# First stage of a hybrid decoder layer: VectorE one head pair behind the projections, chunk products on quarters of the array

## The edit

PE, ACT and DVE each get rounds. In round m DVE works on pair m, while PE turns and multiplies the chunks of pair m - 1 and projects pair m + 1; ACT follows the same order. DVE masks the products of pair m - 1 in two halves inside its own chain of pair m. The projections come in the order k, r, v. The sums are split in two functions that PE calls at different places. The chunk products work per head on 64 rows and 64 columns of the array (a quarter) straight from `ar`; `ar_b`, its copies and its semaphores go. Stretches that only move by an indentation are left out.

```diff
@@ -257,3 +257,2 @@
     ar = a1("ar", [P, 2, 2, SEQ])
-    ar_b = a1("ar_b", [P, 2, 2, SEQ])
     tok = a1("tok", [P, 2, TT, 4, P])
@@ -271,4 +270,5 @@
          "mats_ready", "tok_ready", "bv_ready", "chain"))
-    ar_ready, arb_zero, arb_ready = (sem(s) for s in ("ar_ready", "arb_zero", "arb_ready"))
     store = [sem("store0"), sem("store1")]
+    ORDER = (1, 0, 2)
+    ROUNDS = KD // 2 - 1
     with nc.Block() as block:
@@ -309,4 +309,4 @@
 
-                for t in range(3):
-                    pool.wait_ge(pj_full, m * 3 + t + 1)
+                for n, t in enumerate(ORDER):
+                    pool.wait_ge(pj_full, m * 3 + n + 1)
                     pool.sem_inc(gone_on, 1)
@@ -336,7 +336,7 @@
 
-            def project(m, i, k, t):
+            def project(m, k, n):
 
-                pe.wait_ge(pj_free, m * 3 + t + 1)
+                pe.wait_ge(pj_free, m * 3 + n + 1)
                 for d in range(KD):
-                    mm = nc.tensor.matmul(bank[(3 * k + t) % 2][:, :], w3[:, k, t, d, :], xnT[:, d, :],
+                    mm = nc.tensor.matmul(bank[(3 * k + n) % 2][:, :], w3[:, k, ORDER[n], d, :], xnT[:, d, :],
                                           start=(d == 0), stop=(d == KD - 1))
@@ -351,3 +351,3 @@
 
-            def head_sums(m, k):
+            def key_sums(m, k):
 
@@ -356,2 +356,5 @@
                 nc.tensor.matmul(bank[3][:, :], bones, kk2[:, k, :], start=True, stop=True).then_inc(sb_full, 1)
+
+            def bonus_sums(m, k):
+
                 pe.wait_ge(bon_ready, m + 1)
@@ -360,16 +363,18 @@
 
-            def chunk_products(m, k):
+            def chunk_products(m, k, qq):
 
-                pe.wait_ge(arb_ready, m + 1)
-                for qq in range(2):
-                    for j in range(2):
-                        pe.wait_ge(g_free, m * 4 + 2 * qq + j + 1)
+                pe.wait_ge(turn_ready, m + 1)
+                for h in range(2):
+                    pe.wait_ge(g_free, m * 4 + 2 * qq + h + 1)
                         pe.sem_inc(gone_on, 1)
-                        for c in range(4 * qq + 2 * j, 4 * qq + 2 * j + 2):
-                            cb = slice(64 * (c % 2), 64 * (c % 2) + 64)
-                            t = slice(c * CH, (c + 1) * CH)
-                            dst = bank[4 + j][cb, :].rearrange("p (h n a t) -> p h n a t", h=2, n=2, a=2)
+                for j in range(2):
                             for n, left in enumerate((bet, kap)):
-                                mm = nc.tensor.matmul(dst[:, :, n], left[:, k, t], ar_b[:, :, :, t].rearrange("p a h t -> p h a t"),
-                                                      start=True, stop=True)
+                        for par in range(2):
+                            cb = slice(64 * par, 64 * par + 64)
+                            t = slice((4 * qq + 2 * j + par) * CH, (4 * qq + 2 * j + par + 1) * CH)
+                            for h in range(2):
+                                hb = slice(64 * h, 64 * h + 64)
+                                dst = bank[4 + h][cb, j * 256 + n * P:j * 256 + (n + 1) * P].rearrange("p (a t) -> p a t", a=2)
+                                mm = nc.tensor.matmul(dst, left[hb, k, t], ar[hb, k, :, t], start=True, stop=True)
+                                if j == 1 and n == 1 and par == 1:
                         mm.then_inc(g_full, 1)
@@ -384,26 +389,33 @@
 
-            def step(m, i, k, nxt, i2, k2_):
+            def round_of(m, k, last=None, nxt=None, pair=None):
 
-                pe.wait_ge(w3_in[k2_], i2 * 80 + 80)
-                project(nxt, i2, k2_, 0)
-                head_sums(m, k)
-                project(nxt, i2, k2_, 1)
-                project(nxt, i2, k2_, 2)
-                turns(m, k)
-                up(nxt, k2_, (0,))
-                chunk_products(m, k)
-                up(nxt, k2_, (1,))
+                if last is not None:
+                    turns(last, 1 - k)
+                    chunk_products(last, 1 - k, 0)
+                key_sums(m, k)
+                if nxt is not None:
+                    pe.wait_ge(w3_in[1 - k], pair * 80 + 80)
+                    project(nxt, 1 - k, 0)
+                if last is not None:
+                    chunk_products(last, 1 - k, 1)
+                bonus_sums(m, k)
+                if nxt is not None:
+                    project(nxt, 1 - k, 1)
+                    up(nxt, 1 - k, (0,))
+                    project(nxt, 1 - k, 2)
+                    up(nxt, 1 - k, (1,))
 
             pe.wait_ge(w3_in[0], 80)
-            for t in range(3):
-                project(0, 0, 0, t)
+            for n in range(3):
+                project(0, 0, n)
             pe.wait_ge(low_done, 3)
             up(0, 0)
-            with pe.Fori(0, KD // 2 - 1) as i:
-                step(i * 2, i, 0, i * 2 + 1, i, 1)
-                step(i * 2 + 1, i, 1, i * 2 + 2, i + 1, 0)
-            step(KD - 2, 0, 0, KD - 1, KD // 2 - 1, 1)
-            head_sums(KD - 1, 1)
+            round_of(0, 0, None, 1, 0)
+            with pe.Fori(0, ROUNDS) as i:
+                round_of(i * 2 + 1, 1, i * 2, i * 2 + 2, i + 1)
+                round_of(i * 2 + 2, 0, i * 2 + 1, i * 2 + 3, i + 1)
+            round_of(KD - 1, 1, KD - 2)
             turns(KD - 1, 1)
-            chunk_products(KD - 1, 1)
+            chunk_products(KD - 1, 1, 0)
+            chunk_products(KD - 1, 1, 1)
 
@@ -424,10 +436,10 @@
             act.wait_ge(low_done, 3)
-            def evac_raw(m, k, t):
-                act.wait_ge(pj_full, m * 3 + t + 7)
-                nc.scalar.activation(raw[:, k, t, 1:SEQ + 1], bank[(3 * k + t) % 2][:, :], ACT.Copy).then_inc(raw_ready, 1)
-                act.wait_ge(raw_ready, m * 3 + t + 1)
+            def evac_raw(m, k, n):
+                act.wait_ge(pj_full, m * 3 + n + 7)
+                nc.scalar.activation(raw[:, k, ORDER[n], 1:SEQ + 1], bank[(3 * k + n) % 2][:, :], ACT.Copy).then_inc(raw_ready, 1)
+                act.wait_ge(raw_ready, m * 3 + n + 1)
                 act.sem_inc(pj_free, 1)
 
-            def gates(m, k):
-                for t, (dst, bias) in enumerate(((sgw, R_W0), (sga, R_A0))):
+            def gate(m, k, t):
+                dst, bias = ((sgw, R_W0), (sga, R_A0))[t]
                     act.wait_ge(za_full, m * 2 + t + 5)
@@ -437,9 +449,5 @@
 
-            def exps(m, k):
+            def squares(m, k):
                 act.wait_ge(kk_ready, m + 1)
                 nc.scalar.activation(kk2[:, k, :], kk[:, k, :], ACT.Square).then_inc(kk2_ready, 1)
-                act.wait_ge(cum_ready, m + 1)
-                nc.scalar.activation(pe_[:, k, :], cum[:, k, :], ACT.Exp, scale=-SQE).then_inc(exps_ready, 1)
-                nc.scalar.activation(pi_[:, k, :], cum[:, k, :], ACT.Exp, scale=SQE).then_inc(exps_ready, 1)
-                nc.scalar.activation(pp_[:, k, :], csub[:, k, :], ACT.Exp, scale=-SQE).then_inc(exps_ready, 1)
 
@@ -449,6 +457,14 @@
 
-            def evac_turns(m, k):
+            def exps(m, k):
+                act.wait_ge(cum_ready, m + 1)
+                nc.scalar.activation(pe_[:, k, :], cum[:, k, :], ACT.Exp, scale=-SQE).then_inc(exps_ready, 1)
+                nc.scalar.activation(pi_[:, k, :], cum[:, k, :], ACT.Exp, scale=SQE).then_inc(exps_ready, 1)
+                nc.scalar.activation(pp_[:, k, :], csub[:, k, :], ACT.Exp, scale=-SQE).then_inc(exps_ready, 1)
+                act.wait_ge(exps_ready, m * 3 + 3)
+                act.sem_inc(act_done, 1)
+
+            def evac_turns(m, k, which):
 
                 act.wait_ge(out_free, m + 1)
-                for a in range(4):
+                for a in which:
                     act.wait_ge(t_full, m * 4 + a + 9)
@@ -457,42 +473,30 @@
                     act.sem_inc(t_free, 1)
-                act.sem_inc(act_done, 1)
-
-            def blocks(m, k):
-
-                act.wait_ge(ar_ready, m + 1)
 
-                act.wait_ge(g_free, m * 4 + 2)
-                for n in range(2):
-                    for h in range(2):
-                        hb = slice(64 * h, 64 * h + 64)
-                        ins = nc.scalar.activation(ar_b[hb, n, h, :], ar[hb, k, n, :], ACT.Copy)
-                ins.then_inc(arb_ready, 1)
-
-            act.wait_ge(arb_zero, 1)
-
-            def front(m, k, m_before=None, k_before=None):
+            def round_of(m, k, last=None, nxt=None):
 
-                act.wait_ge(dve_done, m + 1)
-                evac_raw(m, k, 0)
-                if m_before is not None:
-                    norm_root(m_before, k_before)
-                evac_raw(m, k, 1)
-                if m_before is not None:
-                    blocks(m_before, k_before)
-                evac_raw(m, k, 2)
-                if m_before is not None:
-                    evac_turns(m_before, k_before)
-                gates(m, k)
-
-                act.wait_ge(t_full, m * 4 + 4)
+                if last is not None:
+                    evac_turns(last, 1 - k, (0, 1))
+                squares(m, k)
```

(225 more changed lines are left out.)

3 lines of the change are left out of this document (removed).

## What the kernel has to compute

```python
p = p + (prev - p) * mu                       # token shift of the projections r, k, v (16 heads of 64)
w_log = -softplus(-(w0 + tanh(dw) @ w2)) - 0.5
decay = exp(-exp(w_log))
a = sigmoid(a0 + da @ a2)
kk = k * k_k
kk = kk / maximum(sqrt(sum(kk * kk, axis=-1)), 1e-12)      # per head
k = k * (1 + (a - 1) * k_a)
# then a scan over time, per head:
# state = state * w_t + (state @ -kk_t) (kk_t * a_t) + v_t k_t ;  o_t = state @ r_t
bonus = sum(r * k * r_k, axis=-1) * v
```

## The kernel as it stood

| | |
|---|---|
| time, median of 3 runs | 2353.55 us (2353.4 to 2354.58) |
| profiled execution | 2354.47 us, span 2352.8 us |
| span: PE, DVE, ACT busy | 1521.8, 1360.4, 868.5 us |
| 66.8 to 363.6 us, this stage from the second pair's first projection to the last mask | 296.8 us: PE 242.05, DVE 163.97, ACT 114.06 us busy; granted clock 0.91 |
| 380 to 600 us, the next stage | PE 203.16, DVE 144.20 us busy; granted clock 0.97 |
| 870 to 2352 us, most of it experts | PE 847.15, DVE 951.83 us busy; DMA share 0.98 |

### Its profile

One profiled execution on the slowest core, in us unless ns is written; L12 is line 12 of the kernel. 1 busy time (PEld: TensorE's weight loads), 2 busy tenths in 40 slices (PEclk: granted clock), 3 DMA queues, 4 the chain that ended last, 5 costly groups with the idle time before them and its releaser, 6 DMA issues.

```text
span 2352.8 us, 26593 instructions
## 1 busy us (share of the span) xinstructions
PE 1521.8 (65%) x8925; PEld 727.8 (31%) x8935; DVE 1360.4 (58%) x2909; ACT 868.5 (37%) x2344; POOL 604.2 (26%) x566
## 2 busy tenths in 40 slices
PE   6888866999477666756665665665566574444443
PEld 3343423544345533323331331432223251000000
DVE  2546465990130257765476765547686656666763
ACT  2333331010242164443464335355434423433332
POOL 1100000110000123433243334324434324444342
PEclk9999978999788878877876777877677786655555
DMA  4334227225722699999999999999999999999996
GB/s 133 101 99 118 72 81 192 72 72 156 303 99 72 230 363 386 394 400 419 402 370 421 377 402 385 420 399 373 421 373 419 402 417 404 413 405 420 414 413 289
DMA packets 192868, 711.74 MB, mean 303 GB/s; under 512 B 47222, under 2 KB 96744, under 8 KB 125032
## 3 DMA queue, kind: packets, MB, share of 16 engines
q0 software_dynamic: 77696, 550.01, 57.9%
q1 hardware_dynamic: 114904, 159.89, 19.5%
q10 hardware_dynamic: 144, 0.26, 0.0%
HBM read 676.56 MB, written 33.55 MB: 302 GB/s over the span
## 4 chain that ended last, share of the span: by engine, by line
DMA 33%; PE 18%; DVE 8%; ACT 6%; issue 5%; POOL 3%; another core or an unknown queue 2%; SPq 0%; ACTq 0%; POOLq 0%; DVEq 0%
DMA slots<-in_peer_uv,expert 26%; DMA wring<-in_w_tail 7%; PE bank L1436 5%; PE bank L1324 3%; POOL slots L1133 3%; DVE slots L1925 2%; PE bank L1299 1%; PE bank L1448 1%; PE bank L1364 1%; ACT cst L1646 1%; ACT gg L1639 1%; DMA sink<-in_attn_sinks 1%; ACT tail L1481 1%; DVE att_s L1725 1%
## 5 line engine op out<-in xcount | busy, mean ns | idle before, releaser
L1133 POOL DMA_INDIRECT slots<-in_peer_uv,expert x512 | 555.0, 1084 | 1254.0 <-PE bank L1436 838.8
L1925 DVE CUSTOM_DVE_ANT_0 slots<-slots,xr 128x1024 f32<-128x1024 f32 x512 | 619.0, 1225 | 432.0 <-DMA slots<-in_peer_uv,expert 421.5
L1436 PE MATMUL bank<-slots,cst 128*32 128x512 f32 x2048 | 397.4, 841 | 397.5 <-ACT cst L1646 397.2
L1634 ACT ACTIVATE gel<-dots 128x2 f32<-128x2 f32 x256 | 51.8, 202 | 563.0 <-DVE dots L1925 560.6
L1436 PEld LDWEIGHTS bank<-slots,cst 128*32 128x32 f32 x2048 | 50.7, 127 | 613.7 <-ACT cst L1646 558.8
L1324 PE MATMUL bank<-tail,wring 128*128 128x128 f32 x1280 | 179.9, 304 | 73.1 <-DMA wring<-in_w_tail 72.2
L1324 PEld LDWEIGHTS bank<-tail,wring 128*128 128x128 f32 x1280 | 169.1, 215 | 106.9 <-issue 76.1
L750 PE MATMUL bank<-xnT,wr 128*128 128x512 f32 x416 | 182.2, 597 | 17.3 <-DMA wr<-in_w_in 17.2
L341 PE MATMUL bank<-xnT,w 128*128 128x512 f32 x384 | 176.3, 618 | 0.0
L1646 ACT ACTIVATE cst<-cst,gg 128x32 f32<-128x32 f32 x512 | 136.8, 313 | 23.8 <-ACT gg L1639 0.4
L1639 ACT ACTIVATE gg<-gel,gate 128x1 f32<-128x1 f32 x512 | 122.8, 287 | 10.3
(11 more groups left out here) (292 smaller groups left out, 2115.9 us busy)
## 6 DMA issues: line engine op xcount, KB each, us to landing
wring<-in_w_tail SPq DMA_DIRECT2D x128, 512.0 KB, 8.7
tail<-solve_dram SPq DMA_DIRECT2D x7, 2304.0 KB, 12.7
w<-in_w_in POOLq DMA_DIRECT2D x24, 512.0 KB, 4.9
wr<-in_w_in SPq DMA_DIRECT2D x5, 2048.0 KB, 8.5
solve_dram<-tok SPq DMA_DIRECT2D x32, 256.0 KB, 2.9
slots<-in_peer_uv,expert POOLq DMA_INDIRECT x512, 12.9
solve_dram<-mats SPq DMA_DIRECT2D x16, 384.0 KB, 3.0
tail<-att_dram SPq DMA_DIRECT2D x4, 1536.0 KB, 14.4
```

What stands on the lines that cost most here:

```text
L1133: pool.indirect_dma_start(slot(n), None, peer_uv, bass.IndirectOffsetOnAxis(ap=expert[:, at:at + 1], axis=0)).then_inc(row_in[n % NS], 16)
L1436: mm = nc.tensor.matmul(bank[f][32 * c:32 * c + 32, :], wdiag[:, at % 4, k, :], slot(2 * at + k)[:, D + f * 512:D + (f + 1) * 512], start= ...
L1634: nc.scalar.activation(gel[:, at % 4, :], dots[:, at % 4, :], ACT.Gelu).then_inc(gel_done, 1)
L1925: nc.vector.tensor_tensor_reduce(u_row, u_row, xr[:, g % 2, :], 1.0, 0.0, ALU.mult, ALU.add, dots[:, at % 4, k:k + 1]).then_inc(dot_done, 1)
```

## Forecast, written ahead of the run

PE was to become the limit at about 31.5 us a round: six middle rounds save 42 to 44 us, the first about 9, the last pays about 3, together about 49; 2304 us, 8 in 10 between 2290 and 2322.

## Timing with the edit

Run time went down by 2.4%.

The changed kernel takes 2295.86 us (2294.19 to 2300.23, 4 runs) against 2353.48 us before; the ratio is 0.9758, with a 95% interval of 0.9741 to 0.9774. That is 57.6 us less. The profiled execution has a span of 2293.2 us, 59.6 us less than before.

A forecast was written before the change was run, and what follows sets the result against it.

The forecast's parts named there:

- Both engines idle for each other; the skew takes both waits away.: In the 67 to 363 us stage, DVE idles 11.1 to 11.4 us a pair, PE 5.1; working on different pairs removes both.
- DVE's idle time: DVE's wait each pair for PE's chunk products, 91.1 us over 8 pairs, was to go, leaving DVE about 25 us a pair.
- PE becomes the limit, DVE hides beneath it.: In the skewed rounds PE needs about 31.8 us a pair and DVE about 25, so PE sets the pace.
- A middle round of 31.5 us instead of 38.4, so 7 us each, 42 to 44 in six.: Six middle rounds of the stage fall from 38.4 us a pair to about 31.5, saving 42 to 44 us.
- the chunk products: PE's quarter matmuls: present 4 us a pair taken as unchanged; side-by-side row groups could save about 1, issue pace cost 2.
- The clock: PE loses about 1.5 us a pair at a lower clock behind its wait for DVE's bonus input; this goes too.
- First round 9 us less, last round 3 us more.: First round, without products or turns, saves about 9 us; last, set by DVE with pair 6's masks added, pays about 3.
- The strongest way to the other side was that the small products run at issue pace, 12 us a pair.: Quarter products on PE take 12 us a pair instead of 4, a round 40 us or more, ending at 2365; slower 0.03.

## Review

### Why the prediction was right, and where a term was off

The forecast was 2304 us, 2290 to 2322, and the kernel took 2295.86, from 2353.48. The way was right; the gain was forecast as 49 us and was 57.6. The main cause is the new order of PE's work: PE no longer waits ahead of the bonus sums (its idle time fell from 5.7 to 1.0 us a round), and its granted clock in the middle rounds rose from 0.93 to 1.00.

- **Both engines idle for each other; the skew takes both waits away.** That the new order is the main cause is right. With the new order alone, and the products as they were, the kernel took 2305.11 us, 48.2 less than the kernel before beside it. With the quarter products alone, in the old order, it took 2357.95 us, 4.7 more, so no gain. Two things in the step were off. The wait was read as one for DVE's bonus input; but that input was ready some 2 us before PE went on (189.19 against 191.14 us), and what ended the wait was the release of the key sums' bank, which stood behind ScalarE's root. And DVE has not "long made" the input now: it is ready 6.5 us behind the start of the key sums, later than the 3.7 us before, and some 2 us ahead of PE. What takes the wait away is the work that stands between the two sums, a projection of 7 us and half of the products. Of that work the projection alone could have been put there in the old order. From the rows of the kernel before I estimate 32 to 33 us a round for that, against 38.75 before and 32.15 with the whole new order. It was not run, so the share of the skew itself stays open.
- **DVE's idle time.** Ahead of the masks it fell from 91.1 to 32.2 us in the stage. It is no gain of its own beside the other: in the middle rounds before, PE never waited for DVE but at the bonus sums, so DVE's idling mattered only by how late that one wait ended.
- **PE becomes the limit, DVE hides beneath it.** Right. A reciprocal of 3.35 us added to DVE's chain of each pair left five middle rounds at 152.2 us, as without it; the stage ended 4.4 us later, 3.7 of them in its last round.
- **A middle round of 31.5 us instead of 38.4, so 7 us each, 42 to 44 in six.** It was 30.43 instead of 38.75, so 8.3 each, 50.0 in six. The mis-sized term was mainly the chunk products: I took them as unchanged at some 4 us a pair, and on quarters they took 2.06 us. With full-row products a round was 32.15 us, so they are 1.7 us of the 8.3. The two other terms were 5.1 us of waiting and 1.5 us of lower clock, which make 31.8; the 31.5 has no term behind it. They came out as 4.7 and 1.9 us, 6.6 together as forecast. The 5.1 is a mean with the last round's 6.55 in it, and the six middle waits were 4.8. Besides, 38.4 was one pair's time; the mean of six was 38.75.
- **The clock.** I put 1.5 us a pair on the lower clock behind PE's wait. From the stretches, PE's busy time a round was 196.31 / 230 x 38.75 = 33.1 us before, 184.42 / 190 x 32.15 = 31.2 with the new order alone, and 174.01 / 180 x 30.43 = 29.4 in the changed kernel. So the clock (0.93 before, 1.00 in both others) gave 1.9 us, the quarters 1.8 us, and the idle time of PE, from 5.7 to 1.0 us, the other 4.7: together 8.3 before rounding. The lower clock shows behind the waits: before, the bonus sums that had waited 6.55 us took 2.05 us, where the same two records take 1.02 to 1.13 us in the rounds of the changed kernel that do not wait. The clock is also where the quarter products' saving went in the old order: there it was 0.89, and PE's busy time a round 33.5 us in spite of the shorter products, with 0.6 us more of waits.
- **First round 9 us less, last round 3 us more.** From the first projection of pair 1 to the end of PE's round 33.8 us before (66.82 to 100.59), and 27.2 now from the same point in time (66.82 to 94.03): 6.6 less. The last round is 30.5 us before (333.1 to 363.6) and 31.2 now (276.84 to 308.0): 0.7 more. Both were mis-sized by about 2 us, in opposite senses, and cancel in the sum, which is luck: 6.6 + 49.7 - 0.7 = 55.6 us by PE's marks.
- **The strongest way to the other side was that the small products run at issue pace, 12 us a pair.** It did not come: 64 records took 2.06 us. It hangs on their order. With the same matmuls one quarter after the other, half the products took 2.49 us instead of 1.03, and the kernel 2313.51 us in its one run.

### What to carry to other kernels

Where the engine that could set the pace waits in the middle of an item, put other work between that place and what it waits for: the round then costs its work and no sum of waits. Putting two engines on different items is one way to have such work at hand, and the one that was run here; look first whether moving a single operation does it. The time that the other engine idles counts only through that wait. Do this ahead of making the work cheaper: the quarter products gained nothing in the old order and 9 us in the new one. Size each part of such a change in the order that will hold after it, since there a saving on the engine that sets the pace counts in full, and one on the other counts for nothing. And read which semaphore ended a wait, not only which engine gave it.

### What the runs showed of the hardware

Matmuls of 64 rows and 64 columns in four different quarters of the array ran side by side: their records of 128 columns came at 32 ns each over a half of the products. Half-width ones, of 256 columns and all rows, came at 1.93 us / 16 = 121 ns. A matmul stands as two records; counted by matmuls, both sets pass the same 4096 columns a pair. The projections, which use the whole array, need 7.13 us for 16 records of 512 columns, which is 111 ns for each 128 and 223 ns for each 256. So the products before took little more than half of that already, and the quarters less than a third; the step from one to the other was worth a factor of about two (1.93 to 1.03 us a half) and not of four. The Trainium skill (TensorE: Matmul & The Clock Gate, Part 3: Packing small matmuls) states that matmuls in different tiles of the array run concurrently; the trace agrees. That a queue with four matmuls of one quarter in a row still overlaps in part (78 ns a record, against the 111 ns) I had not expected.

The filled rounds also ran at the full clock from 100 to 280 us, where the kernel before had 0.93 from 100 to 330 us: the idle time of PE, 4.7 us more a round, went with another 1.9 us through the clock. It was not only so behind the longest waits. With the quarter products in the old order, waits of 3.8 and 1.9 us a round went with a clock of 0.89; and with the products one quarter after the other it was 0.97 and 0.94 in two neighbouring stretches of 35 us, with no wait over 1.2 us.
